# Modulation products in four column groups, twelve of them among the first expert ups, and one-hots shared by two engines

## The diff under test

The modulation chunk becomes four 256-wide products, one for each group of 32 output partitions, that accumulate over the four chunks of a group; a group then has 256 columns of partial sums, two transposes and two short reductions. Twelve modulation chunks move into the stream after every second of the early ups (numbers 3, 5, ..., 25), and their rows are kept in unused rows of G; the other 60 come as two per unit. ScalarE makes the weighed one-hots of tokens 6 and 7 of every unit, as relu(gate - gate * |row - index|), in two pairs of operations; VectorE those of tokens 0 to 5. The first chunk of the expert stream is split by ScalarE and GpSimd before the one-hot stage ends, the second by GpSimd after it, and the first up waits for one unit fewer. Small activations (SiLU of the condition, the three steps for the decays) move from the start of the early ups into the feature stage.

```diff
 UNITS = T // 8
-ADA_UNITS = UNITS - 2
+EARLY = 12
+OWN = 6
 ORDER = [
...
 NCH = _n
+AFTER = range(3, 3 + 2 * EARLY, 2)
+C_PRE, C_ADA = [], []
+_n = C0["pre"]
+for _i in range(PRE):
+    C_PRE.append(_n)
+    _n += 1
+    if _i in AFTER:
+        C_ADA.append(_n)
+        _n += 1
+C_ADA += range(_n, C0["peer"])
+assert len(C_ADA) == MODB
+def last_pre(slot):
+    return max(c for c in C_PRE if c % 4 == slot)
 COLS = {}
...
 def ada_through(n):
-    return min(MODB, (n + 1) * MODB // ADA_UNITS)
-def turn_after(done):
-    return done // 4 - 1 if done >= 6 and done % 4 == 2 else None
+    return min(MODB, EARLY + 2 * (n + 1))
+GROUPS = MODB // 4
+EARLY_GROUPS = EARLY // 4
+TURN_UNIT = [max(2 * g - (EARLY_GROUPS + 1), g) for g in range(GROUPS)]
+assert len(set(TURN_UNIT)) == GROUPS and TURN_UNIT[-1] < UNITS - 1
 def at(first, step, it):
...
         OI = [sb("OI0", [P, 8, P], 32768 + 3 * 4096), sb("OI1", [P, 8, P], 32768)]
-        MROW = sb("MROW", [P, 2, 512], 32768 + 2 * 4096)
-        SLT = sb("SLT", [P, 3, T], AHP)
+        MROW = sb("MROW", [P, 2, 256], 32768 + 2 * 4096)
         IOTA = sb("IOTA", [P, P])
+        SLT = sb("SLT", [P, 4, T], AHP)
         assert place[0] <= REG
...
         ring_evac = s["ring_evac"]
-        ADA, ADA_END = C0["ada"], C0["ada"] + MODB
+        ADA_END = C0["peer"]
         def split_index(c):
-            return c if c < ADA else c - MODB
+            return c - sum(a < c for a in C_ADA)
+        def early_row(g):
+            return G[:, PRE_ROW - 16 + 2 * g:PRE_ROW - 14 + 2 * g, P:2 * P]
         U_ALR, U_FEAT = 3, 4
...
                 sp.dma_start(dst, a[name]).then_inc(s["const_landed"], 16)
-            with sp.Fori(0, ADA // 4) as it:
+            looped = C0["pre"] // 4
+            with sp.Fori(0, looped) as it:
                 for j in range(4):
...
                     load(j, it * 4 + (j + 4))
-            sp.wait_ge(lo_ready, ADA)
-            load(0, ADA + 3)
-            with sp.Fori(0, MODB // 4) as it:
-                for j in range(4):
-                    sp.wait_ge(chunk_done, at(ADA + 1 + j, 4, it))
-                    load((ADA + 4 + j) % 4, it * 4 + (ADA + 4 + j))
+            for c in range(4 * looped, ADA_END):
+                if c in C_ADA:
+                    sp.wait_ge(chunk_done, c + 1)
+                else:
+                    sp.wait_ge(lo_ready, split_index(c) + 1)
+                load(c % 4, c + 4)
             with sp.Fori(0, (NCH - ADA_END - 4) // 4) as it:
...
             pool.memset(WST[64:128, :, 0:64], 0.0).then_inc(s["pool_consts"], 1)
+            pool.wait_ge(s["pool_consts"], 4)
+            pool.memset(CS[:, :, :], 0.0).then_inc(s["cs_zeroed"], 1)
+            pool.wait_ge(s["cs_zeroed"], 1)
             pool.wait_ge(ring_evac, U_WOUT)
...
             pool.wait_ge(s["iota_ready"], 1)
-            pool.iota(IOTA[:, :], [[1, P]], 0, 0, allow_small_or_imprecise_dtypes=True).then_inc(s["iota_ready"], 1)
-            pool.wait_ge(s["pool_consts"], 4)
-            pool.memset(CS[:, :, :], 0.0).then_inc(s["cs_zeroed"], 1)
-            pool.wait_ge(lo_ready, C0["wq"] + 2)
-            for c in range(C0["wq"] + 2, ADA):
-                pool.wait_ge(hi_ready, c + 1)
+            def pool_lo(c):
+                pool.wait_ge(hi_ready, split_index(c) + 1)
                 pool.tensor_tensor(WL[:, c % 4, :], RAW[:, c % 4, :], WH[:, c % 4, :].bitcast(F32),
                                    ALU.subtract).then_inc(lo_ready, 1)
+            pool.wait_ge(lo_ready, C0["wq"] + 2)
+            for c in [*range(C0["wq"] + 2, C0["pre"]), *C_PRE]:
+                pool_lo(c)
+            pool.wait_ge(chunk_done, last_pre(2) + 1)
+            pool.iota(IOTA[:, :], [[1, P]], 0, 0, allow_small_or_imprecise_dtypes=True).then_inc(s["iota_ready"], 1)
+            pool_lo(C0["peer"])
+            pool.wait_ge(s["row_turned"], GROUPS)
+            pool.wait_ge(s["onehot_ready"], UNITS)
+            pool.wait_ge(s["act_hots"], UNITS)
+            pool_lo(C0["peer"] + 1)
             pool.wait_ge(chunk_done, C0["peer"] + PRE + 3 + 2 * 63 + 1)
...
                 if round_ == 0:
+                    act.wait_ge(s["const_landed"], 16 * 11)
                     act.wait_ge(s["z_ready"], 1)
+                    act.activation(LGD[:, 1, :], LGD[:, 0, :], ACT.Abs)
                     step.link(act.activation(LG1[:, :, :], ps[:, 4:6, :], ACT.Abs))
+                    act.activation(LGD[:, 1, :], LGD[:, 1, :], ACT.Exp, scale=-1.0)
                     step.link(act.activation(LG1[:, :, :], LG1[:, :, :], ACT.Exp, scale=-1.0))
                     act.activation(LG1[:, :, :], LG1[:, :, :], ACT.Ln, bias=ONES[:, 0:1]).then_inc(s["ln_ready"], 1)
+                    act.activation(LGD[:, 2, :], LGD[:, 1, :], ACT.Ln, bias=ONES[:, 0:1]).then_inc(s["lgd_ready"], 1)
                 elif round_ == 1:
...
                     act.activation(PROJ[:, 4 * n + j, :], ps[:, (U_FEAT + j) % 4, 0:T], func).then_inc(ring_evac, 1)
+                    if (n, j) == (1, 0):
+                        act.wait_ge(s["cs_zeroed"], 1)
+                        act.activation(CS[:, :, 0:2], CS2[:, :, :], ACT.Silu).then_inc(s["cs_ready"], 1)
                     if j == 0:
...
             scores(15, 3, None)
-            act.wait_ge(s["const_landed"], 16 * 11)
-            act.wait_ge(s["cs_zeroed"], 1)
-            act.activation(CS[:, :, 0:2], CS2[:, :, :], ACT.Silu).then_inc(s["cs_ready"], 1)
-            step.link(act.activation(LGD[:, 1, :], LGD[:, 0, :], ACT.Abs))
-            step.link(act.activation(LGD[:, 1, :], LGD[:, 1, :], ACT.Exp, scale=-1.0))
-            act.activation(LGD[:, 2, :], LGD[:, 1, :], ACT.Ln, bias=ONES[:, 0:1]).then_inc(s["lgd_ready"], 1)
             for i in range(PRE):
-                c = C0["pre"] + i
-                if i and c + 2 < ADA:
-                    split_hi(c + 2)
+                c = C_PRE[i]
+                if i and i + 2 < PRE:
+                    split_hi(C_PRE[i + 2])
                 act.wait_ge(chunk_done, c + 1)
...
                     act.activation(SLT[:, 0:2, :], ps[:, 4, :].rearrange("p (a t) -> p a t", t=T), ACT.Copy)
-                    act.activation(SLT[:, 2, :], ps[:, 5, 0:T], ACT.Copy).then_inc(s["slots_ready"], 1)
+                    act.activation(SLT[:, 2, :], ps[:, 5, 0:T], ACT.Copy)
+                    act.activation(SLT[:, 3, :], ps[:, 5, 0:T], ACT.Copy, scale=-1.0).then_inc(s["slots_ready"], 1)
+                for g in range(EARLY_GROUPS):
+                    if i == AFTER[4 * g + 3] + 1:
+                        act.wait_ge(chunk_done, C_ADA[4 * g + 3] + 1)
+                        act.activation(early_row(g), ps[:, 6 + g % 2, 0:256].rearrange("p (i j) -> p i j", i=2),
+                                       ACT.Copy).then_inc(s["mrow_ready"], 1)
+            def hots(n):
+                q = n % 2
+                if n < 2:
+                    act.wait_ge(chunk_done, last_pre((3, 0)[n]) + 1)
+                else:
+                    act.wait_ge(s["onehot_used"], n + 1)
+                for t in range(OWN, 8):
+                    own = slice(8 * n + t, 8 * n + t + 1)
+                    ins = act.activation(OI[q][:, t, :], IOTA[:, :], ACT.Abs, bias=SLT[:, 0, own], scale=-1.0)
+                step.link(ins)
+                for t in range(OWN, 8):
+                    own = slice(8 * n + t, 8 * n + t + 1)
+                    ins = act.activation(OI[q][:, t, :], OI[q][:, t, :], ACT.Relu, bias=SLT[:, 2, own],
+                                         scale=SLT[:, 3, own])
+                ins.then_inc(s["act_hots"], 1)
+            PC = C0["peer"]
             act.sem_inc(s["g_ready"], 2)
-            done = 0
+            act.wait_ge(s["iota_ready"], 2)
+            act.wait_ge(s["slots_ready"], 1)
+            hots(0)
             for n in range(UNITS):
+                if n + 1 < UNITS:
+                    hots(n + 1)
                 act.wait_ge(s["onehot_used"], n + 3)
...
                                ACT.Copy).then_inc(s["g_ready"], 1)
-                while done < MODB // 4 and ada_through(n) >= 4 * done + 4:
-                    act.wait_ge(chunk_done, ADA + 4 * done + 4)
-                    if done >= 2:
-                        act.wait_ge(s["row_turned"], done - 1)
-                    act.activation(MROW[:, done % 2, :], ps[:, 6 + done % 2, :], ACT.Copy).then_inc(s["mrow_ready"], 1)
-                    done += 1
-            PC = C0["peer"]
+                for g in range(EARLY_GROUPS, GROUPS):
+                    if ada_through(n - 1) < 4 * g + 4 == ada_through(n):
+                        act.wait_ge(chunk_done, C_ADA[4 * g + 3] + 1)
+                        if g >= EARLY_GROUPS + 2:
+                            act.wait_ge(s["row_turned"], g - 1)
+                        act.activation(MROW[:, g % 2, :], ps[:, 6 + g % 2, 0:256], ACT.Copy).then_inc(s["mrow_ready"], 1)
+                if n == UNITS - 2:
+                    split_hi(PC)
             PQ = PC + PRE
...
```

(105 more changed lines are left out.)

## The program it belongs to

```python
def peer(x, w_q, sub_k1, sub_k2, expert_u, expert_v):
    ...                         # top 16 of 128 x 128 experts for 8 heads: idx, gates
    def block(args):
        xx, ii, gg = args
        u = expert_u[ii]
        h = jnp.einsum('tkd,td->tk', u, xx).astype(f32)
        a = (jax.nn.gelu(h) * gg).astype(x.dtype)
        return jnp.einsum('tk,tkd->td', a, expert_v[ii])
    ...

def second_block(x, c, ctx, c_ctx, w_ada, b_ada, ...):
        mod_x = (jax.nn.silu(c) @ w_ada[l] + b_ada[l])[:, None, :]
        mod_c = (jax.nn.silu(c_ctx) @ w_ada[l] + b_ada[l])[None, None, :]
        ...                     # nine shifts, scales and gates of 1024 each
        x = x + 0.5 * g1x * swiglu(modulate(rmsnorm_2(x, norm_ffn1[l]), sh1x, sc1x), w13_ffn1[l], w2_ffn1[l])
        ...
```

## Baseline

| what | value |
|---|---|
| time, median of 3 (lowest to highest) | 2179.15 us (2177.07 to 2179.18) |
| the profiled execution | 2179.9 us, of which the profile's span is 2178.1 us |
| TensorE matmuls busy in the span | 2117.0 us (97%) |
| VectorE busy | 1221.8 us (56%) |
| ScalarE busy | 979.5 us (45%) |
| GpSimd busy | 131.7 us (6%) |
| TensorE's granted clock | 9 or more tenths in every slice |
| load of a 512 KB chunk, issue to landing, median | 3.4 us |
| rounding a chunk to its high part on ScalarE, mean | 1052 ns |
| highest transfer rate of the 40 slices of the span | 299 GB/s |
| one-hot stage, first to last one-hot product | 378.3 to 508.0 us |

### One profiled run, no edit

The page is one execution under the profiler, slowest core; times in us unless marked ns, Lnnn a source line. Parts: engine busy times, 40 slices in busy tenths (PEclk is TensorE's granted clock), DMA queues, the critical chain, the costliest instruction groups (busy, mean ns, idle before and its releaser), DMA issues.

```text
span 2178.1 us, 35314 instructions
## 1 busy us (share of the span) xinstructions
PE 2117.0 (97%) x12398; PEld 1822.3 (84%) x12398; DVE 1221.8 (56%) x2092; ACT 979.5 (45%) x1412; POOL 131.7 (6%) x70
## 2 busy tenths in 40 slices
PE   8999999999999999999999999999999999999997
PEld 6899999557888888888888888887888888899996
DVE  4457796886666666666665333323545434356554
ACT  4644554224555555555554222213433334336763
POOL 0000677000000000000000000000000000000001
PEclk9999999999999999999999999999999999999999
DMA  6435354887655555565552332322223245254563
GB/s 222 129 129 171 126 165 155 299 298 231 193 189 190 184 192 184 188 206 191 185 177 106 96 96 96 106 96 82 97 97 116 85 140 191 88 184 140 182 198 116
DMA packets 95224, 343.79 MB, mean 158 GB/s; under 512 B 10962, under 2 KB 11474, under 8 KB 94772
## 3 DMA queue, kind: packets, MB, share of 16 engines
q1 hardware_dynamic: 93908, 337.28, 47.0%
q0 software_dynamic: 1248, 5.57, 0.7%
HBM read 341.76 MB, written 1.05 MB: 157 GB/s over the span
## 4 chain that ended last, share of the span: by engine, by line
PE 91%; DVE 3%; DMA 2%; ACT 2%; POOL 1%; issue 1%; ACTq 0%; SPq 0%; DVEq 0%; POOLq 0%
PE ps L1499 15%; PE ps L1501 14%; PE ps L1500 14%; PE ps L1728 8%; PE ps L1742 5%; PE ps L1744 5%; PE ps L1743 5%; PE ps L1730 4%; PE ps L1530 2%; PE ps L1532 2%; PE ps L1531 2%; PE ps L1703 2%; PE ps L1679 2%; DMA RAW<-in_wstream 2%; PE ps L1881 1%; POOL WL L403 1%
## 5 line engine op out<-in xcount | busy, mean ns | idle before, releaser
L886 DVE TENSOR_TENSOR WL<-RAW,WH 128x1024 fp32r<-128x1024 f32 x519 | 627.1, 1224 | 491.9 <-ACT WH L444 488.6
L444 ACT ACTIVATE WH<-RAW 128x1024 fp32r<-128x1024 f32 x565 | 584.8, 1052 | 277.9 <-PE ps L1501 119.9
L1499 PE MATMUL ps<-XH,WH 128*128 128x256 f32 (+1 forms) x1200 | 384.8, 321 | 6.0 <-DVE XL L903 3.6
L1500 PE MATMUL ps<-XL,WH 128*128 128x256 f32 (+1 forms) x1200 | 379.0, 316 | 0.0
L1501 PE MATMUL ps<-XH,WL 128*128 128x256 f32 (+1 forms) x1200 | 379.0, 316 | 0.0
L1728 PE MATMUL ps<-XHL,WH 128*128 128x512 f32 x752 | 268.6, 397 | 0.0
L1499 PEld LDWEIGHTS ps<-XH,WH 128*128 128x128 f32 x1200 | 229.1, 191 | 25.3 <-DVE XL L903 4.4
L1500 PEld LDWEIGHTS ps<-XL,WH 128*128 128x128 f32 x1200 | 229.3, 191 | 15.3 <-issue 1.0
L1501 PEld LDWEIGHTS ps<-XH,WL 128*128 128x128 f32 x1200 | 229.2, 191 | 14.5
L1499 PE MATMUL ps<-XHL,WH 128*128 128x256 f32 x696 | 204.6, 294 | 17.7 <-DVE XHL L901 7.8
L1730 PE MATMUL ps<-XHL,WL 128*128 128x256 f32 x752 | 210.9, 280 | 0.0
(11 more groups left out here) (304 smaller groups left out, 3034.0 us busy)
## 6 DMA issues: line engine op xcount, KB each, us to landing
RAW<-in_wstream SPq DMA_DIRECT2D x637, 512.0 KB, 3.4
H<-in_xT SPq DMA_DIRECT2D x1, 1024.0 KB, 4.8
CTX<-in_ctxT POOLq DMA_DIRECT2D x1, 1024.0 KB, 6.7
HX<-in_ctxT POOLq DMA_DIRECT2D x1, 1024.0 KB, 6.0
DIST<-in_dist POOLq DMA_DIRECT2D x1, 1024.0 KB, 5.0
out<-Y SPq DMA_DIRECT2D x4, 256.0 KB, 2.8
MASK<-in_mask POOLq DMA_DIRECT2D x1, 512.0 KB, 3.9
DFTL<-in_dftl POOLq DMA_DIRECT2D x1, 512.0 KB, 3.8
```

The source lines that it names most:

```text
L444: act.activation(WH[:, slot, :], RAW[:, slot, :], ACT.Copy).then_inc(hi_ready, 1)
L886: dve.tensor_tensor(WL[:, slot, :], RAW[:, slot, :], WH[:, slot, :].bitcast(F32), ALU.subtract).then_inc(lo_ready, 1)
L1499: pe.matmul(dst, wh, xh, start=start, stop=False, skip_group_check=not check)
L1500: pe.matmul(dst, wh, xl, start=False, stop=False, skip_group_check=not check)
```

## Measured

About level: a run takes 0.47% less time than it did.

The changed kernel took 2169.11 us (median of 8 runs, 2166.55 to 2174.16) against 2179.51 us for the kernel before (8 runs, 2177.07 to 2180.91): ratio 0.9953, 95% interval 0.9943 to 0.9962. It is faster by 10.4 us. The profiled execution took 2167.95 us, its span is 2166.1 us, 12.0 less than before.

The account below looks back on a forecast made before the run. VectorE was taken to bound the one-hot stage, transfers close behind, and TensorE the early ups. Terms -16 (stage), -1.5 (early split), +12 (moved chunks), -3 (activations) gave -8.5, so 2170.5 us, range 2162 to 2178.

Parts of the forecast that it names:

- Faster, near 2170.5 us: Whole kernel: 2170.5 us, range 2162 to 2178; faster by over 0.2% given 0.77, within 0.2% 0.13, slower 0.10.
- the sum of -8.5 us: Whole kernel: -16 one-hot stage, -1.5 its end, +12 early ups, -3 small activations.
- The ring slot: Early ups: moved chunks hold a slot, 7.2 us against 6.3, stalling every second time by 0.9, some 6 us more.
- The end of the stage: Behind the one-hot stage: the early split of the first expert chunk shortens TensorE's wait by 1.5 us.
- VectorE is the fullest there: One-hot stage before: VectorE needs 3.88 of 4.06 us a unit, transfers close behind at 287 GB/s.
- the forecast's 1.98 and 1.7 us a unit: One-hot stage before: TensorE's time per unit, 1.98 us for 16 one-hot records and 1.7 for modulation.
- The size of the stage's gain: One-hot stage: 3.55 us a unit after the change, 114 us in all, 16 us less.
- The price of a chunk: One-hot stage after: two 512 KB chunks a unit at 299 GB/s take 3.5 us.
- The cost among the early ups: Early ups: twelve moved chunks cost 6 us of products plus some 6 of slot stalls, 12 us, less 3 for activations.
- The gain from moving the small activations: Early ups: moving them and their table loads out saves 3 of 4.3 us TensorE waited on GpSimd's low parts.

## Looking back

### Why the time fell by 10 us, and where the prediction was right or wrong

The main cause: the one-hot stage was limited by how fast the 512 KB modulation chunks arrived through the ring of four slots, about 1.8 us each, and twelve of them were taken out of it. 72 chunks took 129.7 us (1.80 each), 60 take 105.6 (1.76 each), so twelve of them are worth 12 x 1.8 = 21.6 us. With twelve chunks moved but VectorE making all eight one-hots of a unit the stage took 113.5 us, 16.2 less than before, and VectorE was then the limit; 7.9 more came when ScalarE took two of the eight. Shown by removal: with all other parts of the change but no chunk moved the kernel took 2179.8 us, ratio 0.9995 (0.9983 to 1.0007); with the modulation loads of that kernel halved in bytes it took 2155.3 us, and its stage fell from 135.8 to 110.1 us. Halving the loads in the kernel before made it 11 us faster. The price of the move was paid among the early ups: 15.4 us more than with no chunk moved.

What was forecast and came:

- Faster, near 2170.5 us: measured 2169.1, inside the range of 2162 to 2178. That the number came so near is in part luck: in the sum of -8.5 us against the measured -10.4 two errors offset each other, as the stage gave 8 us more than forecast and the early ups cost 6 us more.
- The ring slot. The prediction said that the up behind the next product waits for a load that this product releases (landing, high part, GpSimd's low part, 7.2 us against the 6.3 of a round), about every second time, by 0.9 us. The trace after shows this: in one such round ScalarE waited 3.51 us for the chunk, then took 1.06 for the high part, and GpSimd 2.4 for the low part. TensorE waited behind seven of the twelve products, 1.05 us on average. With eight moved chunks after every third up TensorE waited 2.0 us for low parts, after every second 5.6. The Trainium skill, "DMA: Bandwidth & Descriptors", section "Anatomy of one DMA", fits a transfer issued by GpSimd as 2.0 us plus its bytes at 436 GB/s; carried over to the loads here, which SyncE issues, that is 3.2 us for 512 KB, as an estimate. The trace has 3.4 us as the median over the kernel, near it, and 4.8 inside the one-hot stage, where 1.76 us a chunk means that two to three loads are under way at once.
- The end of the stage: 1.5 us forecast for the early split of the first expert chunk, 1.7 measured.

What was wrong:

- The step that failed is the first one: "VectorE is the fullest there", 3.88 us of 4.06 a unit, "with the transfers close behind". 3.88 was added up from the busy times of four groups of VectorE's instructions (120.1 us over the 31 units in the rows), which overlap each other on the engine: the stretch's own row has VectorE busy for 112 us in 130, 3.5 us for each of 32 units. With VectorE making all eight one-hots but twelve chunks moved, the stage took 113.5 us with VectorE busy for 111.8 of them: that is its real limit. So before the change it had 16 us to spare in the stage, and the arrival of the chunks, put second, came first. TensorE's records fill more of the stage than VectorE's, 123.5 of the 129.7 us, with 11.0 us of transposes that the forecast's 1.98 and 1.7 us a unit leave out; but TensorE was not the first limit either, as with no chunk moved and only 112 us of TensorE's work the stage was no shorter (135.8 us in the profile).
- The size of the stage's gain: 16 us forecast, at 3.55 us a unit; 24.1 measured, at 3.3. The price of a chunk was right on average: two at 299 GB/s were put at 3.5 us, 1.75 each, and 60 chunks took 105.6 us, 1.76 each. But 32 units at that price are 64 chunks, and only 60 come; the other four account for 7 of the 8 us. That the mean rate of the stage is 299 GB/s once more is partly luck, as this figure is no ceiling: from 437 to 449 us the kernel after moves 344 GB/s, with TensorE and VectorE both busy all the time.
- Whose gain it is. ScalarE's two one-hots count only once the twelve chunks are gone: without the move the whole rest of the change brings nothing measurable. With it they are worth 7.9 us of stage (113.5 to 105.6) and 3 to 5 us of time (7.1 us less than the kernel before without them, 10.4 with them, each against the runs of the kernel before that were taken with it; 2174.2 and 2169.1 us as they stand; the intervals of the ratios, 0.9955 to 0.998 and 0.9943 to 0.9962, overlap). The four 256-wide products were not run by themselves, so how much of the 16.2 us needs them is not shown.
- The cost among the early ups: 12 us less 3 forecast, 14.7 measured. A round of two ups and a product took 7.3 us on average, where stalls in every second round would have given 6.8. As estimates from the rows: a product moves the next up back by 0.66 us, not 0.5, 8 us for twelve; the waits for low parts are 7.4 us against 2.3 with no chunk moved, 5 more; and the longest of them, near 340 us, let TensorE's granted clock fall to 0.50, and at 0.21 us a product instead of 0.12 that lost 1.5 us. Together 14.5 of the 15.4 us. ScalarE's queue also holds the gelu of one up behind the high part of a later chunk that has not landed, but no product waited for it. The gain from moving the small activations was 0.7 us in place of 3: with them moved and no chunk moved, the waits for low parts fell from 4.3 to 2.3 us, but the first one-hot product waited 2.0 us for ScalarE's one-hots instead of 0.8 for VectorE's, and started at 377.6 us in place of 378.3.

The Trainium skill, "TensorE: Matmul & The Clock Gate", Part 3, says that products with few output partitions run at the same time when each lies in its own group of 32 columns. The trace agrees: the eight records of one moved chunk take 0.64 us together at 391 ns each (median).

Left open: how much of the 1.8 us a chunk is transfer rate and how much the round trip of a four-slot ring (product done, load issued, 4.7 to 5.1 us to landing), since half loads shorten both. The rate alone does not explain it: at the 344 GB/s of the fastest 12 us, with the transfer engines busy for 0.98 of the time, a chunk would be 1.5 us, while the stage before had 287 GB/s and a share of 0.84. Open too is what in the run-to-run spread (2166.6 to 2174.2 us) is clock lost in waits. The runs of 2172 us and more have a mean clock of 0.988 to 0.989, the runs below 2169 have 0.990 to 0.991.

### What to carry to other kernels

Before relieving an engine, divide its busy time in the stage (not the sum of its instructions' durations) by the stage: 112 of 130 us is not a limit, and here relieving it brought nothing until the transfers were thinned. Count the pieces that come and not the slots for them: 60 chunks in 32 units are not two a unit. When work is moved out of a stage limited by transfers, count the bytes that leave it, and look at the ring where they arrive: a chunk that is consumed without a split releases its slot late, and its spacing must leave load, high part and low part (7 us here) between release and use. To test for a limit by arriving data, load half of each chunk and change nothing else; this shortens rate and round trip alike.

### What was not expected of the hardware

- Consecutive instructions of VectorE overlap in the records: the 128x128 tensor_scalar shows 341 ns, but eight of them take 2.14 us, 267 ns each, and different groups overlap as well (120.1 us added up, 112 busy). A stretch's own busy time is the figure to use.
- A wait of TensorE costs twice. After 2.07 us of waiting for a chunk (with products of only 0.64 and 0.86 us on either side) sixteen one-hot records took 3.11 us instead of 2.05, most of it at a granted clock of 0.50.
- ScalarE's weighed one-hots cost more than VectorE's: 391 ns for the Abs and 486 ns for the Relu, both with per-partition operands, against 338 ns for VectorE's single operation on the same 128x128 (all in the kernel after, means of one record).
